# Roots of row norms taken as powers on GpSimd, with their statistics by halves

**Trace summary.** How to read it: one execution, slowest core, us unless ns; L and a number is a source line. 1 busy time by engine, 2 the same in 40 slices (tenths; PEclk the granted TensorE clock), 3 DMA queues, 4 the chain that set the end, 5 groups by cost and what they waited for, 6 DMA issues and landing times.

```text
span 976.3 us, 15752 instructions
## 1 busy us (share of the span) xinstructions
PE 891.1 (91%) x5584; PEld 804.5 (82%) x5584; DVE 700.4 (72%) x955; ACT 506.0 (52%) x723; POOL 66.4 (7%) x72
## 2 busy tenths in 40 slices
PE   4999999999799999999999997987579399999996
PEld 4899999887689898989778777977478299999884
DVE  6877768567657757564646776799967868888656
ACT  4454454436746464545323656554344468888541
POOL 2600000000000000000000000165400000000000
PEclk9999999899999999988869997999879599999998
DMA  7667548395536635443517543433315155556551
GB/s 273 218 202 247 206 160 284 135 341 206 163 129 188 234 129 193 146 165 119 183 68 285 201 141 129 163 115 129 129 65 194 45 182 182 185 180 227 186 190 43
DMA packets 48420, 169.95 MB, mean 174 GB/s; under 512 B 5504, under 2 KB 6016, under 8 KB 48384
## 3 DMA queue, kind: packets, MB, share of 16 engines
q1 hardware_dynamic: 40608, 142.70, 43.0%
q10 hardware_dynamic: 7776, 26.77, 7.6%
HBM read 168.40 MB, written 1.05 MB: 174 GB/s over the span
## 4 chain that ended last, share of the span: by engine, by line
PE 74%; DVE 16%; issue 5%; ACT 3%; DMA 1%; DVEq 0%; ACTq 0%; SPq 0%
PE bank L386 12%; PE bank L387 12%; PE bank L388 12%; PE bank L420 7%; PE bank L421 7%; PE bank L422 7%; DVE wlo L1206 4%; DVE WK L1621 3%; PE bank L662 2%; PE bank L661 2%; PE bank L663 1%; PE bank L490 1%; ACT whi L772 1%; PE bank L556 1%; PE bank L557 1%
## 5 line engine op out<-in xcount | busy, mean ns | idle before, releaser
L1206 DVE TENSOR_TENSOR wlo<-raw,whi 128x1024 fp32r<-128x1024 f32 (+1 forms) x265 | 321.4, 1223 | 141.1 <-ACT whi L772 138.5
L772 ACT ACTIVATE whi<-raw 128x1024 fp32r<-128x1024 f32 (+1 forms) x265 | 273.3, 1040 | 285.6 <-PE bank L388 129.9
L386 PE MATMUL bank<-H,whi 128*128 128x256 f32 x976 | 284.2, 291 | 18.0 <-DVE wlo L1206 12.8
L387 PE MATMUL bank<-H,whi 128*128 128x256 f32 x976 | 280.1, 287 | 0.0
L388 PE MATMUL bank<-H,wlo 128*128 128x256 f32 x976 | 279.8, 287 | 0.0
L386 PEld LDWEIGHTS bank<-H,whi 128*128 128x128 f32 x976 | 191.5, 196 | 21.3 <-DVE wlo L1206 18.6
L387 PEld LDWEIGHTS bank<-H,whi 128*128 128x128 f32 x976 | 191.4, 196 | 0.1
L388 PEld LDWEIGHTS bank<-H,wlo 128*128 128x128 f32 x976 | 191.2, 196 | 0.0
L420 PE MATMUL bank<-whi,Y 128*128 128x512 f32 x216 | 85.9, 398 | 0.0
L421 PE MATMUL bank<-wlo,Y 128*128 128x512 f32 x216 | 85.3, 395 | 0.0
L422 PE MATMUL bank<-whi,Y 128*128 128x512 f32 x216 | 85.2, 395 | 0.0
(11 more groups left out here) (228 smaller groups left out, 1305.0 us busy)
## 6 DMA issues: line engine op xcount, KB each, us to landing
raw<-w_head SPq DMA_DIRECT2D x48, 512.0 KB, 4.3
ada_raw<-ada_in ACTq DMA_DIRECT2D x48, 512.0 KB, 4.3
raw<-w_up SPq DMA_DIRECT2D x44, 512.0 KB, 3.2
raw<-w_down SPq DMA_DIRECT2D x22, 512.0 KB, 3.3
raw<-w_uq SPq DMA_DIRECT2D x24, 384.0 KB, 3.0
raw<-w_ret_out SPq DMA_DIRECT2D x16, 512.0 KB, 4.2
raw<-w_ple_gate SPq DMA_DIRECT2D x16, 512.0 KB, 4.1
raw<-w_mla_gate SPq DMA_DIRECT2D x16, 512.0 KB, 4.3
```

Of the source, the lines that this page charges most:

```text
L386: mm(o, whi[:, s, c], a[:, 0, :], start=start, stop=False)
L387: mm(o, whi[:, s, c], a[:, 1, :], start=False, stop=False)
L772: activation(whi[:, s, 0:n], raw[:, s, 0:n], ACT.Copy).then_inc(hi_done, 1)
L1206: tt(wlo[:, s, 0:n], raw[:, s, 0:n], f32(whi[:, s, 0:n]), ALU.subtract).then_inc(lo_done, 1)
```

**Old kernel.**

| what | value |
|---|---|
| median of 3 runs | 977.87 us (974.67 to 986.47) |
| the profiled execution | 978.32 us, its span 976.3 us |
| mean granted TensorE clock | 0.941 |
| PE busy | 891.1 us (91%) |
| DVE busy | 700.4 us (72%) |
| ACT busy | 506.0 us (52%) |
| POOL busy | 66.4 us (7%) |
| ACT_TABLE_LOAD by `table`, L789 | 15 loads, 19.2 us |

**Reference program.**

```python
def rms_norm(x, g):
    y = x * lax.rsqrt(jnp.mean(x * x, axis=-1, keepdims=True) + NORM_EPS)
    return y * g
...
    for i in range(DEPTH):                       # first block
        h = rms_norm(x, pre_norm_g[i])
        y = retention_branch(h, ...) if i == 0 else mla_branch(h, ...)   # mla: rms_norm of c_q and c_kv
        x = x + rms_norm(y, post_norm_g[i])
        x = x + (p[i] @ ple_w_proj[i]) * jax.nn.sigmoid(x @ ple_w_gate[i])
...
    h = layer_norm(x) * (1.0 + sc1) + sh1        # second block
    ...
    x = layer_norm(ALPHA * x + g1 * mix, ln1_g, ln1_b)
    h = layer_norm(x) * (1.0 + sc2) + sh2
    ...
    x = layer_norm(ALPHA * x + g2 * f, ln2_g, ln2_b)
```

**Change tried.** All twenty square roots of row norms on ScalarE and the reciprocals behind them on VectorE are replaced by operations on GpSimd that give x^(-1/2) at once: a scale and an addition of epsilon, then a power with a column of -0.5. The sum of squares of the post norms is taken in two halves, added on GpSimd. The norm before the second layer takes its mean square on VectorE from bn_stats and bn_aggr (variance plus mean squared) in place of a square pass on ScalarE, and both gate stages take these statistics by halves behind each update. The table loads for the square root go, and the ScalarE waits on its own sums with them. The square roots within retention and the convolution branch stay as they are.

```diff
+            def row_root_of(t, n=1):
+                gtt(rs[:, t, 0:n], ve[:, t, 0:n], mhalf[:, 0:n], ALU.pow).then_inc(row_root, 1)
+            def root_of_sum(n, t):
+                pool.wait_ge(row_sq, n)
+                row_step(gts(ve[:, t, 0:1], ssq[:, t, 0:1], 1.0 / D, RMS_EPS, ALU.mult, ALU.add))
+                row_root_of(t)
+            def root_of_halves(n, t):
+                pool.wait_ge(row_sq, n)
+                row_step(gtt(ve[:, t, 0:1], ssq[:, t, 0:1], ssq[:, t, 1:2], ALU.add))
+                row_step(gts(ve[:, t, 0:1], ve[:, t, 0:1], 1.0 / D, RMS_EPS, ALU.mult, ALU.add))
+                row_root_of(t)
+            def root_of_variance(n, t, eps):
+                pool.wait_ge(row_var, n)
+                row_step(gts(ve[:, t, 0:1], mv[:, t, 1:2], eps, None, ALU.add))
+                row_root_of(t)
...
-            def recip_of(n, t, k=1):
+            def root_of(n):
                 dve.wait_ge(row_root, n)
-                step(nc.vector.reciprocal(rs[:, t, 0:k], rts[:, t, 0:k]))
...
+            def mean_square(t):
+                step(nc.vector.bn_aggr(mv[:, t, :], bst[:, t, :]))
+                stt(mv[:, t, 1:2], mv[:, t, 0:1], mv[:, t, 0:1], mv[:, t, 1:2], ALU.mult, ALU.add).then_inc(row_var, 1)
...
             def out_rows(base, k, ada0):            # ScalarE
+                def square_half(t, h):
+                    c = slice(512 * h, 512 * h + 512)
+                    square_sum(PB[2 + t][:, c], WT[:, t, c], ssq[:, t, h:h + 1])
                 for j in range(16):
+                    if j == 10:
+                        used(base + 7)
+                        square_half(0, 0)
+                        square_half(1, 0)
                     if j == 13:
-                        table(ACT.Sqrt)
                         act.wait_ge(tok_done, k + 1)
-                        square_sum(n_sq + 1, 0, PB[2][:], WT[:, 0, :], ssq[:, 0, 0:1])
-                        row_root_of(0, 0, ssq[:, 0, 0:1], D, "rms_eps")
+                        square_half(0, 1)
                     split(base + j)
...
                 used(base + 15)
-                square_sum(n_sq + 2, 1, PB[3][:], WT[:, 1, :], ssq[:, 1, 0:1])
-                row_root_of(1, 0, ssq[:, 1, 0:1], D, "rms_eps")
+                square_half(1, 1)
...
                 sigmoid(2, 1, 0, x0)                # gate_evac, ScalarE
-                table(ACT.Sqrt)
-                norm(0)
-                table(ACT.Sigmoid)
                 for j in range(5, 8):
                     split(bg + j)
                 used(bg + 7)
                 sigmoid(3, 1, 1, x0)
-                table(ACT.Sqrt)
...
                 update(0, 0, 0, x0)                 # gate_start, VectorE
+                half_stats(0, 0)
...
                 update(1, 0, 1, x0)
+                half_stats(1, 0)
                 split(bg + 4)
                 update(2, 1, 0, x0)
+                half_stats(0, 1)
...
             gate_start(B_PJ0, B_PG0, U_PLE0, X_PLE0)     # first gate stage, VectorE
+            mean_square(0)
             pre_rows(N_PRE1 + 1, 0, ROW_B)
             for j in range(5, 8):
                 split(B_PG0 + j)
             update(3, 1, 1, X_PLE0)
+            half_stats(1, 1)
+            mean_square(1)
             lo_tile(U_PRE1, 0, PB[0])
+            pre_rows(N_PRE1 + 2, 1, ROW_B)
             split(B_MIN)
-            pre_rows(N_PRE1 + 2, 1, ROW_B)
             lo_tile(U_PRE1, 1, PB[1])
...
             gate_start(B_PJ1, B_PG1, U_PLE1, X_PLE1)     # second gate stage, VectorE
-            half_stats(0, 0)
-            half_stats(0, 1)
             variance(0)
-            half_stats(1, 0)
-            centred_rows(N_LNA + 3, 0)
+            centred_rows(N_LNA + 1, 0)
```

More of the change, by code:

```diff
@@ L150, in program @@
         prime = sb("prime", [P, 8])
-        warm = sb("warm", [P, 16])
+        warm = sb("warm", [P, 4])
         ssq = sb("ssq", [P, 2, 2])
-        rts = sb("rts", [P, 2, 2])
+        ve = sb("ve", [P, 2, 2])
+        mhalf = sb("mhalf", [P, 2])
         rs = sb("rs", [P, 2, 2])
@@ L217, in program @@
         tok_done, row_sq, row_root, row_var = sem("tok_done"), sem("row_sq"), sem("row_root"), sem("row_var")
+        pow_step = sem("pow_step")
         dve_step, wt_ready, turned_psum, turn_hi, turn_lo = (sem("dve_step"), sem("wt_ready"), sem("turned_psum"),
@@ L790, in table, with square_sum @@
                 tables[0] += 1
-            def square_sum(n, t, src, o, total):
+            def square_sum(src, o, total):
                 activation(o, src, ACT.Square, accum_out=total).then_inc(row_sq, 1)
-                act.wait_ge(row_sq, n)
-            def row_root_of(t, k, src, size, eps):
-                activation(rts[:, t, k:k + 1], src, ACT.Sqrt, bias=col(eps), scale=1.0 / size).then_inc(row_root, 1)
             def hi_quad(u, t, q, b, parts=((0, 4),), dst=None):
@@ L827, in dyn, with out_rows @@
                 return a[:, bass.ds(t, n), :]
-            def out_rows(base, n, k, n_sq, ada0):
+            def out_rows(base, k, ada0):
+                def square_half(t, h):
+                    c = slice(512 * h, 512 * h + 512)
+                    square_sum(PB[2 + t][:, c], WT[:, t, c], ssq[:, t, h:h + 1])
                 for j in range(16):
+                    if j == 10:
+                        used(base + 7)
+                        square_half(0, 0)
+                        square_half(1, 0)
                     if j == 13:
-                        table(ACT.Sqrt)
                         act.wait_ge(tok_done, k + 1)
-                        square_sum(n_sq + 1, 0, PB[2][:], WT[:, 0, :], ssq[:, 0, 0:1])
-                        row_root_of(0, 0, ssq[:, 0, 0:1], D, "rms_eps")
+                        square_half(0, 1)
                     split(base + j)
@@ L848, in sigmoid, with gate_evac @@
                 activation(SGT[:, n % 2, :], PB[2 + t][:, 512 * h:512 * h + 512], ACT.Sigmoid).then_inc(sig_ready, 1)
-            def gate_evac(bj, bg, u, k, x0, norm):
+            def gate_evac(bj, bg, u, k, x0):
                 split(bj)
@@ L890, in _ @@
             act.wait_ge(const_ready, 1)
-            table(ACT.Sqrt)
             for t in range(2):
                 act.wait_ge((in_x, in_x1)[t], 16)
[L894 to L897, removed]
+                square_sum(X[:, t, :], WT[:, t, :], ssq[:, t, 0:1])
             act.dma_start(maskd[:], mask_in).then_inc(in_const, 16)
@@ L909, in _ @@
             p_hi(0)
+            act.wait_ge(in_cols, 16)
             activation(siluc[:], col("c", 0, 8), ACT.Silu).then_inc(silu_c, 1)
@@ L936, in _ @@
             activation(TAB[:, 2:4, :], mt, ACT.Sin).then_inc(trig_ready, 1)
[L937 to L944, removed]
+            out_rows(B_RO, K_RO, 16)
+            gate_evac(B_PJ0, B_PG0, U_PLE0, K_PG0, X_PLE0)
             for q in range(2):
@@ L947, in _, with qkv_squares @@
             split(B_MIN)
-            pre1(1)
             for q in range(2):
                 hi_quad(U_PRE1, 1, q, PB[1])
[L952 to L956, removed]
+            def qkv_squares(t):
+                square_sum(PB[2 + t][:, 0:768], WT[:, t, 0:768], ssq[:, t, 0:1])
+                square_sum(PB[2 + t][:, 768:1024], WT[:, t, 768:1024], ssq[:, t, 1:2])
             def qkv_hi(t):
@@ L965, in _ @@
             act.wait_ge(tok_done, K_MIN + 2)
-            qkv_root(0)
+            qkv_squares(0)
             for j in range(5, 8):
@@ L969, in _ @@
             used(B_MIN + 7)
-            qkv_root(1)
+            qkv_squares(1)
             p_hi(1)
@@ L1042, in _ @@
             group(3, 0, False)
[L1043 to L1049, removed]
+            out_rows(B_MO, K_MO, 40)
+            gate_evac(B_PJ1, B_PG1, U_PLE1, K_PG1, X_PLE1)
             act.wait_ge(mod_one, 2)
-            lna(1)
             shift_quad(U_LNA, 0, PB[0], 8, 0)
@@ L1122, in _ @@
                     activation(pair(Hh, j - 1), pair(Z, j - 1), ACT.Copy).then_inc(merged_hi, 1)
-            for j in range(5):
+            for j in range(7):
                 split(B_WO + j)
[L1125 to L1135, removed]
             shift_quad(U_LNB, 0, PB[2], 32, 24)
-            var_root(6, 1)
             shifted_hi(U_LNB, 0)
@@ L1183, in _ @@
             hidden_hi(11, FF_TILES - 2)
-            for j in range(2, 15):
+            for j in range(2, 19):
                 split(B_DN + j)
[L1186 to L1190, removed]
         @block.vector
@@ L1245, in step @@
                 dve.wait_ge(dve_step, steps[0])
-            def recip_of(n, t, k=1):
+            def root_of(n):
                 dve.wait_ge(row_root, n)
-                step(nc.vector.reciprocal(rs[:, t, 0:k], rts[:, t, 0:k]))
             def pre_rows(n, t, row):
-                recip_of(n, t)
+                root_of(n)
                 stt(WT[:, t, :], X[:, t, :], rs[:, t, 0:1], row, ALU.mult, ALU.mult).then_inc(wt_ready, 1)
             def post_rows(n, t, row):
-                recip_of(n, t)
+                root_of(n)
```

(66 more changed lines are left out.)

**Effect.** Slower: a run takes 1.1% more time than it did.

| what | before | after |
|---|---|---|
| median, 42 runs each | 986.06 us (971.74 to 991.43) | 987.61 us (980.37 to 992.33) |
| mean of the 42 | 982.7 us | 987.0 us |
| executions below 980 us | 18 of 42 | 0 of 42 |
| profiled execution, span | 976.3 us | 989.2 us |
| mean granted TensorE clock in it | 0.941 | 0.930 |

The ratio is 1.0108, 95% interval 1.0088 to 1.0129. The times of the kernel before fall in two groups, 971.7 to 978.2 us and 985.2 to 991.4 us with nothing between, and this ratio leaves out whatever lies over 1.5% above a kernel's fastest (986.3 us and more for before), so it drops most of the upper group of before and nothing of after. The medians differ by 0.2%, the means by 4.3 us (0.4%).

What follows compares the result with a forecast made beforehand. TensorE is busy for 91% of the span, but at row norms the chain of statistic, root, scaled rows and transposes sets the end; 2.6 + 1.6 + 0.8 - 1.5 - 1.4 = +2.1 us, so 980 us, range 974 to 986.

Steps and rivals of the forecast that it cites:

- An exposed root: Root on the chain that ends a row norm: about 1.2 us on GpSimd, 0.6 to 0.7 us more than before.
- The two stages of layer norms: Second block: two roots of its first layer norm and both of the last, four exposed roots, +2.6 us.
- The two post norms: Sum of halves makes three GpSimd steps, about 1.9 us, against half of a 1.12 us square: +0.8 each, +1.6 us.
- The first gate stage: A 0.70 us statistics pass and the 0.22 us aggregate now precede the first tile's low halves on VectorE: +0.8 us.
- The second gate stage: Statistics move ahead of the wait and a 1.28 us ScalarE table load before the weight splits goes: about -1.5 us.
- At the start nothing moves: At the kernel's start: no change in time, as the first weights land later than the rows need.
- The -1.4 us for idle that swallows latency: Over the whole sum: idle time swallows part of the extra latency, put at -1.4 us.

**Why the prediction was wrong.**

It said +2.1 us, to 980 us, as a sum of latencies on VectorE's path, with a range up to 986. The sum of latencies was nearly right, and the time was not: the median was 987.6 us and the ratio 1.0108.

**The step that failed** is that the sum had no term for TensorE's clock. It took every stage without a changed instruction as unchanged, and it started from 977.87 us, the median of three executions, which belongs to a group of high clock.

The main cause of the measured outcome is the granted clock, and most of it in latent attention, a stage that the change doesn't touch. In the two profiles attention took 206.6 us at a clock of 0.88 against 198.8 us at 0.91, while VectorE and ScalarE did the same work there in the same time. In the eight profiles of this case attention took 196.6 to 209.7 us, and all the rest of the span 777.5 to 782.6 us. The executions of the changed kernel had a mean clock of 0.932; those of the kernel before in the group of 977.87 us had about 0.941 (23 executions). At the 8.8 us for each 0.01 that the kernel before shows, this is 7.9 us, and what the median of 987.6 us has over 977.87 + 1.9 us of latency is 7.8.

Most of that is not the change's doing. The kernel before itself has times in two groups, 18 of 42 executions at 971.7 to 978.2 us and 24 at 985.2 to 991.4, with a mean of 982.7 us, already 4.8 us above 977.87. The change added 4.3 us to this mean. About 1.9 us of the 4.3 are the latency that its steps add by matched matmuls (2.5 to 3.4 us by the comparison at an equal clock); the rest, 2.4 us or less, is what the clock added on average, and that is not clear of the draws: the difference of the two means has a standard error of about 1.2 us. What is clear of the draws is the missing fast group: 18 of 42 below 980 us before, 0 of 42 after.

That this group is gone isn't due to GpSimd as an engine. The kernel before, with repeated reciprocals and statistics on VectorE in the first layer (2.3 us of delay) and no root on GpSimd, had none of 12 runs below 987 us (beside it, unchanged, 15 of 35 were below 979) and a mean 6.1 us higher. The change made only up to the latents' norms had none of 12 below 980.8 us; the change made only behind attention had two of 12 below 980, and with only the first norm's roots changed it was three of 12. The whole change with 0.96 us of extra matmuls at attention's start had a mean of 982.6 us, 4.4 us faster than without them, with ten of 12 executions at a clock of 0.936 or more against 6 of 44; with 1.92 us it was 988.7, with two of 12. So a delay of 1 or 2 us at or ahead of attention changes how often TensorE is granted 1.2 GHz rather than 2.4 GHz, and not in proportion to the delay. The Trainium skill (TensorE: Matmul & The Clock Gate, "What's actually happening") says that the chip's activity window runs freely and that one kernel behaves differently with its phase at the start. The two groups of times of the kernel before fit that, but no run here measures the phase. Why 2 us of latency in the first layer leave hardly an execution at the high clock stays open; that it doesn't take GpSimd is shown.

Point by point, by matched matmuls of the two traces:

- An exposed root costs 0.6 to 0.7 us more: too much. The power took 0.57 us and the addition 0.23; aggregate to scaled rows is 0.98 us against 0.55, +0.43. The two stages of layer norms, put at +2.6 us, cost 1.9.
- The two post norms, put at +1.6 us, cost 1.3: the three GpSimd steps took 0.19, 0.19 and 0.57 us for the first row tile, but 0.66, 1.11 and 1.42 for the second, where VectorE was busy.
- The first gate stage, put at +0.8 us for one statistics pass ahead of the low halves: 1.35. An earlier half statistic also stood in front of a weight split, +0.6 by itself.
- The second gate stage, put at -1.5 us for the table loads and the early statistics: -1.4. Right; the two weren't run apart.
- "At the start nothing moves": wrong, the first products came 1.3 us earlier; a low clock of 3.4 us at 17.4 us then took back 0.7.
- The -1.4 us for idle that swallows latency was a guess without a row, and nothing answers to it. The start's -1.3 us stood in its place by luck, so that the sum of latencies, +1.9, came close to +2.1.
- The starting time, 977.87 us from three runs, lay in the lower group; over 42 runs the kernel before has a median of 986.06. Counting on 977.87 as the kernel's time was a mistake of its own, and it alone would have put the forecast some 5 us under the mean.

**What to carry to other kernels.**

Where a kernel's times fall into two groups with the granted clock telling them apart, one profile of each version compares two draws; count the share of each group over some dozens of runs before crediting or blaming an edit, and compare times at an equal clock: here that separated the edit's own cost (1.1 us measured for 0.96 us of added matmuls) from a mean that moved by 4.4 us the other way. A latency that sums to 0.2% can change how often a dense stage runs at a low clock, and a microsecond of padding ahead of it is a cheap test of that. A root moved to GpSimd costs 0.4 us more where it is exposed and VectorE idle, and its power 2.5 times as long where VectorE is busy; here it paid only in the second gate stage, -1.4 us, where it freed a table load on the path and the statistics moved ahead of a wait as well.

**What the runs showed of the hardware.**

- A one-column power on GpSimd takes 0.56 to 0.57 us beside an idle VectorE and 1.42 us beside a busy one; a one-column scale 0.19 to 0.23 against up to 1.11.
- In latent attention TensorE is busy for 196.3 of 198.8 us in the profile before, and yet the clock falls to half within it, in every profile taken. Its length was 196.6, 198.8, 201.9, 204.2, 206.5, 206.6, 209.7 and 209.7 us in the eight profiles, for the same instructions but for the added matmuls.
- Low stretches fall into a few recurring patterns: the changed kernel and the one with repeats on VectorE had attention of 206.57 and 206.54 us, and two others, one changed only behind attention and one only in its first norm, had 209.69 us both.
- Over 35 executions of the kernel before, the time grew by 8.8 us for each 0.01 of mean granted clock lost, from 975.4 us at 0.943 to 991.9 us at 0.925.
